# PEER key scores and top-16 selection moved from two later stages into the query projection loop

**Profiler page.** One profiled execution on the slowest core, in us unless ns is written; L12 is line 12 of the kernel. 1 busy time (PEld: TensorE's weight loads), 2 busy tenths in 40 slices (PEclk: granted clock), 3 DMA queues, 4 the chain that ended last, 5 costly groups with the idle time before them and its releaser, 6 DMA issues.

```text
span 11336.9 us, 140553 instructions; the slowest of 8 cores (11279.1 to 11336.9 us)
## 1 busy us (share of the span) xinstructions
PE 8965.5 (79%) x39680; PEld 4034.3 (36%) x39680; DVE 5150.1 (45%) x8382; ACT 4009.0 (35%) x5947; POOL 1082.7 (10%) x570
## 2 busy tenths in 40 slices
PE   6876779799999975548888888887078888888884
PEld 6422234244444432223333333333033333333331
DVE  0251210201101102466666666666656666666665
ACT  0031000000000001136666666665056666666663
POOL 0120010101101102000000000000110000000001
PEclk7868889799999985779999999999589999999997
DMA  4011044355444433111111111110121111111110
GB/s 141 33 28 64 12 149 176 138 188 189 175 147 179 182 117 98 58 60 45 45 45 45 45 45 45 45 50 19 37 75 45 45 45 45 45 45 45 45 45 30
DMA packets 246980, 883.53 MB, mean 78 GB/s; under 512 B 24264, under 2 KB 40009, under 8 KB 200396
## 3 DMA queue, kind: packets, MB, share of 16 engines
q1 hardware_dynamic: 246238, 874.54, 22.6%
HBM read 809.47 MB, written 65.01 MB: 77 GB/s over the span
## 4 chain that ended last, share of the span: by engine, by line
PE 49%; DVE 23%; ACT 10%; issue 8%; DMA 7%; POOL 2%; DVEq 1%; ACTq 0%; SPq 0%; POOLq 0%
PE ps L199 48%; DVE Gmx L977 18%; ACT EFx L975 9%; DMA wn<-window 1%; PE ps L924 1%; DVEq L72 1%; ACT L975 1%; DMA xo<-x_own 1%; DMA x_tm<-dfto_s 1%; DMA x1l<-s_x 1%; DVE zt L438 0%; POOL acc L718 0%; DVE m L856 0%; DMA xsf<-xT_full 0%; DMA stg<-peer_uT 0%
## 5 line engine op out<-in xcount | busy, mean ns | idle before, releaser
L977 DVE SCALAR_TENSOR_TENSOR Gmx<-ps,thr_all,EFx 128x512 bf16<-128x512 f32 x4096 | 2976.7, 749 | 1677.0 <-ACT EFx L975 1142.7
L975 ACT ACTIVATE EFx<-ps,bF_all 128x512 bf16<-128x512 f32 x4096 | 2702.2, 687 | 1979.8 <-DVE Gmx L977 1141.9
L199 PE MATMUL ps<-K2rep,qTh 128*128 128x512 bf16 x4096 | 1594.7, 389 | 586.6 <-DVE Gmx L977 585.5
L199 PE MATMUL ps<-Gmx,identb 128*128 128x512 bf16 x4096 | 1592.8, 390 | 318.2 <-DVE Gmx L977 317.7
L199 PE MATMUL ps<-UTb,h2T 128*128 128x512 bf16 x4096 | 1567.3, 387 | 169.8 <-POOL UTb L897 158.3
L199 PE MATMUL ps<-K1s,qTh 128*128 128x512 bf16 x4096 | 1598.6, 390 | 13.1 <-POOL K1s L903 13.1
L199 PE MATMUL ps<-Vb,AGT 128*128 128x512 bf16 x4096 | 1080.4, 387 | 1.6 <-ACT AGT L928 1.6
L199 PEld LDWEIGHTS ps<-K2rep,qTh 128*128 128x128 bf16 x4096 | 404.4, 99 | 1180.1 <-issue 820.7
L199 PEld LDWEIGHTS ps<-Gmx,identb 128*128 128x128 bf16 x4096 | 407.9, 100 | 1013.1 <-issue 614.8
L940 DVE TENSOR_TENSOR acc<-acc,ps 128x512 f32<-128x512 f32 x1024 | 694.3, 678 | 13.6 <-PE ps L199 11.7
L902 POOL CAST Vb<-stg 128x4096 bf16<-128x4096 f32 x64 | 230.4, 3600 | 4405.7 <-PE ps L199 4369.0
(11 more groups left out here) (203 smaller groups left out, 8351.7 us busy)
## 6 DMA issues: line engine op xcount, KB each, us to landing
tabc<-dft_c SPq DMA_DIRECT2D x160, 1024.0 KB, 6.0
tabs<-dft_s SPq DMA_DIRECT2D x160, 1024.0 KB, 5.9
stg<-peer_uT SPq DMA_DIRECT2D x64, 2048.0 KB, 11.5
stg<-peer_v SPq DMA_DIRECT2D x64, 2048.0 KB, 7.8
s_spec<-spt SPq DMA_DIRECT2D x64, 512.0 KB, 3.0
stl<-s_spec SPq DMA_DIRECT2D x64, 512.0 KB, 6.4
wmst<-w_mod SPq DMA_DIRECT2D x12, 2048.0 KB, 10.4
xsf<-xT_full SPq DMA_DIRECT2D x16, 1024.0 KB, 6.0
```

The costliest lines, as they stand in the source:

```text
L199: T.op("pe", lambda e: e.matmul(ps, lhsT=lhsT, rhs=rhs, start=start, stop=stop), reads=reads, writes=writes)
L975: T.op("act", lambda e, ef=ef, psD=psD, gt=gt, h=h: e.activation(out=ef[:], in_=psD[:], func=AF.Exp, bias=bF_all[:, gt, h:h + 1]), reads=[ ...
L977: T.op("dve", lambda e, gm=gm, psD=psD, ef=ef, gt=gt, h=h: e.scalar_tensor_tensor(out=gm[:], in0=psD[:], scalar=thr_all[:, gt, h:h + 1], i ...
```

**Timings so far.**

| what | us |
|---|---|
| time, two runs | 11312.15 and 11872.62 (median 11592.39) |
| profiled execution, its own time | 11338.45 |
| its span on the slowest core (core 3) | 11336.9 |
| spans of all cores | 11279.1 to 11336.9 |
| PE busy | 8965.5 (79%) |
| DVE busy | 5150.1 (45%) |
| ACT busy | 4009.0 (35%) |

**Reference program.**

```python
def peer_mixer(h, wq, keys1, keys2, u_tab, v_tab):        # h: tokens x 1024
    ...
    def retrieve(xb):                                     # 128 tokens at a time
        q = (xb @ wq).reshape(b, PEER_BLOCK, PEER_HEADS, 2, half)        # 8 heads x 2 x 128
        s1 = jnp.einsum('bthd,kd->bthk', q[..., 0, :], keys1)            # 128 scores each
        s2 = jnp.einsum('bthd,kd->bthk', q[..., 1, :], keys2)
        v1, i1 = lax.top_k(s1, 16)
        v2, i2 = lax.top_k(s2, 16)
        cand_s = (v1[..., :, None] + v2[..., None, :])                   # 256 sums per head
        ...
        top_s, pos = lax.top_k(cand_s, 16)
        g = jax.nn.softmax(top_s, axis=-1)
        act = jax.nn.gelu(jnp.einsum('bthkd,btd->bthk', u_tab[experts], xb), approximate=False)
        return jnp.einsum('bthk,bthkd->btd', act * g, v_tab[experts])
```

**Change tried.** The projection loop now runs over 16 tiles of 128 tokens, and within each over the 16 query blocks. Each block is projected with 128 token columns instead of 512, copied to bf16, stored (256 stores of a quarter of the size), and at once multiplied with its keys into one of the banks 0 to 3. When all 16 are done, the selection of that tile follows, with the same operations as before, in the same loop body. The two passes no longer select; they load their queries and go on to the dense part. The keys are prepared before the loop, and `thr_all` and `bF_all` live through both passes.

```diff
+            with Phase(T) as sd1:
+                kst = sbt(sd1, "kst", [128, 2, 128]); b_kst = Buf()
+                T.dma(kst[:, 0, :], D["keys1T"][:, :], writes=[b_kst])
+                T.dma(kst[:, 1, :], D["keys2T"][:, :], writes=[b_kst])
...
-            qo = [sbt(sq, "qo%d" % i, [128, 512], BF16) for i in range(2)]; b_qo = bufs(2)
+            qo = [sbt(sq, "qo%d" % i, [128, 128], BF16) for i in range(4)]; b_qo = bufs(4)
             it = 0
-            for ck in range(16):
-                for tb in range(4):
-                    ps, bps = psum()
+            for gt in range(16):
+                banks = [(PSB[i], PSBUF[i]) for i in range(4)]
+                for ck in range(16):
+                    ps, bps = (PSB[4], PSBUF[4]) if ck % 2 == 0 else (PSB[5], PSBUF[5])
+                    pq = ps[:, (ck // 2 % 4) * 128:(ck // 2 % 4 + 1) * 128]
                     for ch in range(8):
-                        mm(ps[:], wqb[:, ch, ck * 128:(ck + 1) * 128], h2T[:, ch, tb * 512:(tb + 1) * 512], ch == 0, ch == 7,
-                           [b_wqb[ck // 4]] + b_h2T[tb * 4:(tb + 1) * 4], [bps])
-                    q_, bq = qo[it % 2], b_qo[it % 2]
+                        mm(pq, wqb[:, ch, ck * 128:(ck + 1) * 128], h2T[:, ch, gt * 128:(gt + 1) * 128], ch == 0, ch == 7,
+                           [b_wqb[ck // 4], b_h2T[gt]], [bps])
+                    q_, bq = qo[it % 4], b_qo[it % 4]
                     it += 1
-                    evac(q_[:], ps[:], [bps], [bq])
-                    T.dma(sq_r[:, ck, tb * 512:(tb + 1) * 512], q_[:], reads=[bq], writes=[SB["s_qT"][ck * 4 + tb]])
+                    evac(q_[:], pq, [bps], [bq])
+                    T.dma(sq_r[:, ck, gt * 128:(gt + 1) * 128], q_[:], reads=[bq], writes=[SB["s_qT"][ck * 4 + gt // 4]])
+                    sps, sbps = banks[ck // 4]
+                    mm(sps[:, (ck % 4) * 128:(ck % 4 + 1) * 128], q_[:], (k1b if ck % 2 == 0 else k2b)[:], True, True, [bq, b_kb], [sbps])
+                srcs = []
+                for ck in range(16):
+                    ps, bps = banks[ck // 4]
+                    srcs.append((ps[:, (ck % 4) * 128:(ck % 4 + 1) * 128], bps))
+                for ck in range(16):
+                    src, bps = srcs[ck]
+                    T.op("dve", lambda e, ck=ck, src=src: e.max(out=m16[:, ck, 0:8], in_=src), reads=[bps], writes=[b_m16s[ck]])
...
+                T.op("act", lambda e: e.activation(out=d16[:], in_=d16[:], func=AF.Exp), reads=[b_d16], writes=[b_d16])
+                T.op("dve", lambda e: e.tensor_reduce(out=zz[:], in_=d16[:], axis=AX.X, op=ALU.add), reads=[b_d16], writes=[b_zz])
+                T.op("act", lambda e: e.activation(out=zz[:], in_=zz[:], func=AF.Ln), reads=[b_zz], writes=[b_zz])
...
             for pss in range(2):
                 with Phase(T) as sp_:
                     qTh = sbt(sp_, "qTh", [128, 16, 1024], BF16); b_qTh = Buf()
                     acc = sbt(sp_, "acc", [128, 8, DM]); b_acc = bufs(8)
                     T.dma(qTh[:], sq_r[:, :, pss * 1024:(pss + 1) * 1024], reads=SB["s_qT"], writes=[b_qTh])
                     T.op("pool", lambda e: e.memset(acc[:], 0.0), writes=b_acc)
-                    with Phase(T) as sp1:
...
-                        for t in range(8):
-                            gt = pss * 8 + t
-                            banks = [psum() for _ in range(4)]
-                            for ck in range(16):
-                                ps, bps = banks[ck // 4]
-                                mm(ps[:, (ck % 4) * 128:(ck % 4 + 1) * 128], qTh[:, ck, t * 128:(t + 1) * 128], (k1b if ck % 2 == 0 else k2b)[:], True, True,
-                                   [b_qTh, b_kb], [bps])
...
                     with Phase(T) as sp3:
```

More of the change, by code:

```diff
@@ L721, in build @@
         sq_r = D["s_qT"].rearrange("p (k n) -> p k n", k=16)
+        k1b = sbt(st, "k1b", [128, 128], BF16); k2b = sbt(st, "k2b", [128, 128], BF16); b_kb = Buf()
+        K2rep = sbt(st, "K2rep", [128, 4, 128], BF16); b_K2rep = Buf()
+        thr_all = sbt(st, "thr_all", [128, 16, 8]); bF_all = sbt(st, "bF_all", [128, 16, 8]); b_thr = bufs(16)
         with Phase(T) as sq:
@@ L785, in build @@
                                  scale=ops1[:, 8 + ch, 0:1], bias=modT[:, 24 + ch, 0:1])
-            qo = [sbt(sq, "qo%d" % i, [128, 512], BF16) for i in range(2)]; b_qo = bufs(2)
-            it = 0
-            for ck in range(16):
-                for tb in range(4):
-                    ps, bps = psum()
+            with Phase(T) as sd1:
+                kst = sbt(sd1, "kst", [128, 2, 128]); b_kst = Buf()
+                T.dma(kst[:, 0, :], D["keys1T"][:, :], writes=[b_kst])
+                T.dma(kst[:, 1, :], D["keys2T"][:, :], writes=[b_kst])
+                T.op("dve", lambda e: e.tensor_copy(out=k1b[:], in_=kst[:, 0, :]), reads=[b_kst], writes=[b_kb])
+                T.op("dve", lambda e: e.tensor_copy(out=k2b[:], in_=kst[:, 1, :]), reads=[b_kst], writes=[b_kb])
+                T.op("dve", lambda e: e.tensor_copy(out=K2rep[:], in_=kst[:, 1:2, :].to_broadcast([128, 4, 128])), reads=[b_kst], writes=[b_K2rep])
@@ new lines, in build @@
+            m16 = sbt(sq, "m16", [128, 16, 16]); b_m16s = bufs(16)
+            tmpk = sbt(sq, "tmpk", [128, 16, 128]); b_tmpk = bufs(16)
+            tmp2k = sbt(sq, "tmp2k", [128, 8, 256]); b_tmp2k = bufs(8)
+            b_c16s = bufs(8)
+            tmp = sbt(sq, "tk_tmp", [128, 128]); b_tmp = Buf()
+            cand = sbt(sq, "cand", [128, 8, 256]); b_cand = Buf()
+            tmp2 = sbt(sq, "tk_tmp2", [128, 256]); b_tmp2 = Buf()
+            c16 = sbt(sq, "c16", [128, 8, 16]); b_c16 = Buf()
@@ new lines, in build @@
+            d16 = sbt(sq, "d16", [128, 8, 16]); b_d16 = Buf()
+            zz = sbt(sq, "zz", [128, 8]); b_zz = Buf()
+            qo = [sbt(sq, "qo%d" % i, [128, 128], BF16) for i in range(4)]; b_qo = bufs(4)
+            it = 0
+            for gt in range(16):
[3 more added lines that the diff above has]
+                    pq = ps[:, (ck // 2 % 4) * 128:(ck // 2 % 4 + 1) * 128]
@@ new lines, in build @@
+                srcs = []
[5 more added lines that the diff above has]
+                    T.op("dve", lambda e, ck=ck, src=src: e.max(out=m16[:, ck, 0:8], in_=src), reads=[bps], writes=[b_m16s[ck]])
+                for ck in range(16):
+                    src, bps = srcs[ck]
+                    T.op("dve", lambda e, ck=ck, src=src: e.match_replace(out=tmpk[:, ck, :], in_to_replace=m16[:, ck, 0:8], in_values=src, imm_value=-1e30),
+                         reads=[bps, b_m16s[ck]], writes=[b_tmpk[ck]])
@@ new lines, in build @@
+                for ck in range(16):
+                    T.op("dve", lambda e, ck=ck: e.max(out=m16[:, ck, 8:16], in_=tmpk[:, ck, :]), reads=[b_tmpk[ck]], writes=[b_m16s[ck]])
+                m16v = m16[:].rearrange("p (h two) k -> p h two k", two=2)
+                T.op("dve", lambda e, m16v=m16v: e.tensor_tensor(
+                    out=cand[:].rearrange("p h (a b) -> p h a b", a=16),
+                    in0=m16v[:, :, 0, :].unsqueeze(3).to_broadcast([128, 8, 16, 16]),
+                    in1=m16v[:, :, 1, :].unsqueeze(2).to_broadcast([128, 8, 16, 16]), op=ALU.add), reads=b_m16s, writes=[b_cand])
@@ new lines, in build @@
+                for h in range(8):
+                    T.op("dve", lambda e, h=h: e.max(out=c16[:, h, 0:8], in_=cand[:, h, :]), reads=[b_cand], writes=[b_c16s[h]])
+                for h in range(8):
+                    T.op("dve", lambda e, h=h: e.match_replace(out=tmp2k[:, h, :], in_to_replace=c16[:, h, 0:8], in_values=cand[:, h, :], imm_value=-1e30),
+                         reads=[b_cand, b_c16s[h]], writes=[b_tmp2k[h]])
+                for h in range(8):
+                    T.op("dve", lambda e, h=h: e.max(out=c16[:, h, 8:16], in_=tmp2k[:, h, :]), reads=[b_tmp2k[h]], writes=[b_c16s[h]])
@@ new lines, in build @@
+                T.op("dve", lambda e: e.tensor_tensor(out=d16[:], in0=c16[:], in1=c16[:, :, 0:1].to_broadcast([128, 8, 16]), op=ALU.subtract),
+                     reads=b_c16s, writes=[b_d16])
+                T.op("act", lambda e: e.activation(out=d16[:], in_=d16[:], func=AF.Exp), reads=[b_d16], writes=[b_d16])
+                T.op("dve", lambda e: e.tensor_reduce(out=zz[:], in_=d16[:], axis=AX.X, op=ALU.add), reads=[b_d16], writes=[b_zz])
+                T.op("act", lambda e: e.activation(out=zz[:], in_=zz[:], func=AF.Ln), reads=[b_zz], writes=[b_zz])
@@ L799, in build @@
+                T.op("dve", lambda e: e.tensor_tensor(out=zz[:], in0=zz[:], in1=c16[:, :, 0], op=ALU.add), reads=[b_zz] + b_c16s, writes=[b_zz])
+                T.op("dve", lambda e, gt=gt: e.tensor_scalar(out=bF_all[:, gt, :], in0=zz[:], scalar1=-1.0, scalar2=None, op0=ALU.mult), reads=[b_zz], writes=[b_thr[gt]])
+                T.op("dve", lambda e, gt=gt: e.tensor_scalar(out=thr_all[:, gt, :], in0=c16[:, :, 15], scalar1=-1e-5, scalar2=None, op0=ALU.add), reads=b_c16s, writes=[b_thr[gt]])
         if "d_x1o" in dbgn:
```

(3 more changed lines are left out.)

**After the run.** Slower: a run takes 2.4% more time than it did.

Over 11 executions the changed kernel took 12189.08 us in the median (11614.07 to 12206.84), the kernel before 11392.13 us over 10 (11312.15 to 11923.28). The ratio is **1.0243, 95% interval 1.0169 to 1.0317**: clearly slower, but whether by more than 2% is open. In time it is 276 us in the mean (11614 and 11622 us against six times from 11312 to 11428), and about 300 us against the four shortest of the six, 11312 to 11322.

A forecast was written before the change was run, and what follows sets the result against it. It expected instruction order to make projection and selection alternate: 235 us more for the loop, some 20 us given back, net about 215 us on 11312 us, giving 11530 us, range 11450 to 11650.

The forecast's parts named there:

- The program order: Fused loop: ACT's exponential and logarithm precede its next first-block copy, so PE gets one block ahead and projection and selection alternate.
- strongest rival case: Fused loop: projection runs ahead under DVE, loop about 410 us, kernel about 11200 us; no separate chance given.
- three terms of the sum: Whole kernel: loop 270 us more at low clock or 150 at full, 235 chosen; some 20 us given back.
- The clock: Fused loop: PE half idle gives the low clock, 270 us more; full clock 150 more; something between expected, 235 us.
- The block: One projected query block at low clock: matmuls, copy, hand-overs and key product take 1.6 us; sixteen take 25.6 us.
- What was given back: Both passes: first expert weights, 11.8 us, load while queries arrive, 13.5 us, instead of after selection; some 20 us saved.
- Nothing else should move: Rest of the kernel: no time change outside the fused loop and the earlier load of first expert weights.

**Why the prediction was right in its direction and short in its size.**

**The main cause.** The fused loop takes 800 us for what took 499 us before: 113 us of projection and two selections of 193 us. Of these 301 us, 234 come from one thing: each key product is issued right behind its own block's copy. PE runs its matmuls in program order, so it stands still for every copy, and the gaps also hold TensorE at its low clock. With the key product issued one block later and nothing else changed, the loop took 566 us. The rest is the narrow form (128-column matmuls, small stores, two PSUM banks instead of eight): put alone into the kernel before, it made the projection 185 us instead of 113, 72 us more. The two add up: 499 + 72 = 571 us, and the fused loop without the wait is at 566.

**Wait and clock apart.** With 10 useless matmuls put into each wait the mean clock in the loop rose from 0.50 to 0.73 and the loop fell from 800 to 715 us. So at least 85 of the 234 us are the clock's, and at most 149 us are the wait. The split is not exact, since the first 7 us of each tile still ran mostly at the low clock. Whether the 22 us pause between two tiles has a part in the low clock is only partly answered: with PE kept busy through all but the last 3.30 us of it, the clock was at 1.00 when the next tile began and back at 0.50 in its second block, and the kernel stayed at 11603 us. The Trainium skill says in "TensorE: Matmul & The Clock Gate", section "What's actually happening", that the low clock is the default and activity lifts it; here it was 0.50 through the changed loop and 0.73 with the waits filled, so the trace agrees.

**The program order, predicted right.** The prediction said that ACT's exponential and logarithm stand ahead of the next tile's first copy, and that projection and selection therefore take turns. In the trace ACT makes that copy right behind the logarithm, and PE stands 22 us and more between each two tiles, 334.9 us in all. With the next projection issued ahead of the selection, and its copies all on ACT, the loop took 394 us, a tile 24 us, and the kernel 11201 us, 0.99 of before. That is the prediction's strongest rival case, "about 410 us, and the kernel about 11200 us"; it needs another order of issue. The turns by themselves cost nothing against the kernel before, which also ran the two one after the other: they are the gain that the change did not collect.

**The step that failed: three terms of the sum.** The prediction added 235 us for the loop and took off 20 for an earlier load of weights, 215 us in all. Measured from the start of the projection to the end, it is 296 us: 301 for the loop, and 5 given back. The 81 us between are the clock (35), the loop at the low clock (31) and what was given back (15).

- The clock. Between 270 us more for the low clock and 150 for the full one the prediction chose 235. The clock was 0.50 throughout, so the term should have been 270.
- The block. At the low clock one block was put at 1.6 us and took 1.73. The eight matmuls (1.06 us) and the copy (0.27 us) were about right; the two hand-overs were put at 0.1 us together and measured 0.20 + 0.15 us, which the key product, put at 0.11 and measured at 0.06 us, makes up in small part. Over 256 blocks the 0.13 us are 33 us. Two more slips nearly cancel: the prediction's own 25.6 + 23 us a tile are 48.6 and not 48 (10 us over 16 tiles), and the pause was 22.3 us and not 23 (11 us). As measured, 16 blocks of 1.73 us and 22.3 us of pause make a tile of 50.0 us.
- What was given back. 20 us were expected from loading the first expert weights while the queries arrive. That load grew from 11.81 us to 21.26 and 20.36 us, since both transfers ran at once, and won about 8 us. Another 10 us came from what the prediction did not count: from the loop to the query load it is now 6 us instead of 16, mostly because the keys are prepared earlier. Yet only 5 us are left at the end, because the dense parts of the two passes took 3099.5 and 3100.1 us where they had taken 3096.0 and 3089.8 (one core each; cores of one execution differ by up to 9 us here). Why is open.

**The number.** The forecast of 11530 us falls short; its range of 11450 to 11650 us holds 11614 and 11622 us, but not the median of all executions, 12189 us. The prediction said "Nothing else should move", and this is the step that failed for the median: it had no term for the lower granted clock in stages in front of and behind the change. In the profiled execution the slowest core was 561 us late when it came to the projection (5146 us against 4585 us in the kernel before), and behind that only the 296 us were added. Whether the change has a part in this was not tried, and the cause stays open. That 11614 and 11622 us lie in the range owes more to its width than to the sum.

**What to carry to other kernels.**

A product that reads a copy of what PE has just computed should be issued at least one block later: behind its own copy it cost the copy, two hand-overs and, in this loop, the full clock. When two stages are fused to overlap, look at what each in-order queue must pass first: ACT's small operations at a tile's end here held back everything, and moving the next tile's projection ahead of them, with its copies on ACT, turned 800 us into 394. The saving from a fused stage also has to carry what the smaller tiles cost, here 72 us on 113.

**What the runs showed of the hardware.**

Gaps of 0.6 us behind each copy, with eight matmuls and a key product between them, kept the granted clock at 0.50 through the whole loop of 800 us. With ten more matmuls in each gap the clock was at 1.00 after the first 7 us of a tile and stayed there for the rest of its blocks, at 1.3 us a block. These useless matmuls made the kernel 79 us faster.

A full clock at the start did not last through gapped work. After 20 us of dense matmuls, at clock 1.00 from about the fifth microsecond on, PE stood 3.30 us, still at 1.00, and ran one gapped block in 1.28 us; in the second block the clock fell to 0.50. Which of the two, pause or gaps, brought it down was not separated.

A hand-over from a 128-column matmul to the copy took 0.20 us beyond its modelled end, and from the copy to the next matmul 0.15 us; over the two hand-overs that is more than the copy's 0.27 us.

A load of expert weights that took 11.69 us alone took 21.26 us when it was issued 0.6 us behind the load of the queries, which took 13.5 us by itself before.
